# Moving the last eight gate transposes of a hybrid decoder from TensorE to VectorE, and shifting the attention's steps by a chunk

### What is the reference?

```python
def memory_attend(q_m, z_m, q_norm_g, mem_k, mem_v):
    ...
    p = jax.nn.softmax(s, axis=-1)
    o = jnp.einsum('bhsm,bmhd->bshd', p, mem_v.astype(jnp.float32)).reshape(bsz, seq, MEM_WIDTH)
    return (o * jax.nn.silu(z_m.astype(jnp.float32))).astype(q_m.dtype)

def odd_layer(h, norm_g, w_in, q_norm_c, k_norm_c, q_norm_m, w_out, mem_k, mem_v):
    p = rms_norm(h, norm_g) @ w_in
    cuts = [SB_WIDTH, 2 * SB_WIDTH, 3 * SB_WIDTH, 4 * SB_WIDTH, 4 * SB_WIDTH + MEM_WIDTH]
    q_c, k_c, v_c, z_c, q_m, z_m = jnp.split(p, cuts, axis=-1)
    ...
    o = stick_breaking_attention(q, k, heads(v_c)).reshape(bsz, seq, SB_WIDTH)
    o_c = (o * jax.nn.silu(z_c.astype(f32))).astype(h.dtype)
    o_m = memory_attend(q_m, z_m, q_norm_m, mem_k, mem_v)
    return jnp.concatenate([o_c, o_m], axis=-1) @ w_out
```

### What was edited?

The memory attention's gates in the odd layer (`zT` 32 to 39) are no longer transposed by TensorE and copied by ScalarE: two more groups of `zb`, four steps each, transpose them on VectorE straight into `mix`, and `zT` is placed three chunks after the first of the four. In the schedule of the stick-breaking attention, the four `sbT` of a group (a scaling on ScalarE) are half a chunk apart, where it was a quarter, and `sbo` of the first head of each group comes one chunk after its `sbc`, as in the other heads, where it was two. What follows in the group moves up by a chunk with it.

```diff
@@ -293,16 +293,18 @@
     for g in range(4):
-        s = [(("sbn", g), 5)] + [(("sbB", 8 * g + i), 1) for i in range(8)] + [(("sbT", h), .25) for h in range(4 * g, 4 * g + 4)]
+        s = [(("sbn", g), 5)] + [(("sbB", 8 * g + i), 1) for i in range(8)] + [(("sbT", h), .5) for h in range(4 * g, 4 * g + 4)]
         s += [("at", after(J_ODIN + 4 * g + 3)), (("tab", g), 0)]
         for h in range(4 * g, 4 * g + 4):
-            s += [(("sbz", h), 2), (("sbe", h), 1), (("zT", 16 + h), 0), (("sbc", h), 1 if h % 4 else 2), (("sbo", h), 0)]
+            s += [(("sbz", h), 2), (("sbe", h), 1), (("zT", 16 + h), 0), (("sbc", h), 1), (("sbo", h), 0)]
         p = stream(6, max(p, after(J_ODIN + 4 * g + 1)), s)
         stream(5, after(J_ODIN + 4 * g + 3) - 1, [(("zb", 4 * g + i), 1) for i in range(4)])
+    last_head = p
     p = stream(6, max(p + 1, after(J_ODIN + 17)), [(("mqs", 2), 1.5), (("mqs", 3), 1.5)]
                + [(("mqT", dt), .5) for dt in range(8, 16)])
-    stream(4, after(J_ODIN + 18), [(("zT", n), 1) for n in range(32, 36)])
-    stream(4, after(J_ODIN + 19) - 1, [(("zT", n), 1) for n in range(36, 40)])
+    for m, at in ((4, after(J_ODIN + 18) - 1), (5, max(after(J_ODIN + 19) - 1, int(last_head) + 1))):
+        stream(4, at, [(("zb", 4 * m + i), 1) for i in range(4)])
+        stream(4, at + 3, [(("zT", 16 + 4 * m + i), 1) for i in range(4)])
     p = stream(6, max(p, after(J_ODIN + 19)), attend(4))
@@ -1151,11 +1153,7 @@
                 elif n < 16:
                     sc.wait_ge(s_ow, 16)
-                elif n == 32:
-                    sc.wait_ge(s_xl, F_H)
-                elif n == 37:
-                    sc.wait_ge(s_sbW, 16)
-                if n < 16 or n >= 32:
+                if n < 16:
                     act(mix[:, kt, :], M[3][:, 0:S], ACT.Copy)
                     act(M[3][:, S:2 * S], M[3][:, 0:S], ACT.Tanh, scale=0.5).then_inc(s_zc, 1)
                     return
@@ -1584,11 +1582,13 @@
             def do_zb(i):
-                g, a = divmod(i, 4)
-                j, slot, _, kt = zsource(16 + 4 * g)
+                m, a = divmod(i, 4)
+                j, slot, _, kt = zsource(16 + 4 * m)
                 if a == 0:
                     ve.wait_ge(*evac_done(j))
-                    ve.wait_ge(s_xl, F_OM)
+                    ve.wait_ge(s_xl, F_OM if m < 4 else F_H)
+                    if m == 5:
+                        ve.wait_ge(s_sbW, 16)
                 src = proj[32 * a:32 * a + 32, slot, :, :].rearrange("p t (h n) -> p h t n", h=4)
@@ -1935,7 +1935,7 @@
             def do_zT(n):
-                if 16 <= n < 32:
+                if n >= 16:
                     return
```

### Where does the old version spend its time?

One profiled execution on the slowest core, in us unless ns is written; L12 is line 12 of the kernel. 1 busy time (PEld: TensorE's weight loads), 2 busy tenths in 40 slices (PEclk: granted clock), 3 DMA queues, 4 the chain that ended last, 5 costly groups with the idle time before them and its releaser, 6 DMA issues.

```text
span 1346.3 us, 18222 instructions
## 1 busy us (share of the span) xinstructions
PE 1336.6 (99%) x6829; PEld 1136.0 (84%) x6829; DVE 960.1 (71%) x1466; ACT 753.1 (56%) x1209; POOL 103.5 (8%) x104
## 2 busy tenths in 40 slices
PE   9999999999999999999999999999999999999998
PEld 8998899888888888888888888888888888888887
DVE  5557679898998988835656477688697787556663
ACT  6556623476346566755346455847757667665341
POOL 2000301003010000000000120020020200000000
PEclk9999999999999999999999999999999999999999
DMA  9655554555645855654454755465565565644652
GB/s 316 196 184 175 145 174 140 152 176 161 204 130 176 288 178 171 206 171 152 148 181 144 246 173 167 161 206 157 186 203 172 171 190 154 202 149 136 203 188 79
DMA packets 134513, 239.32 MB, mean 178 GB/s; under 512 B 13936, under 2 KB 19993, under 8 KB 134425
## 3 DMA queue, kind: packets, MB, share of 16 engines
q1 hardware_dynamic: 131705, 233.43, 55.1%
q10 hardware_dynamic: 2720, 4.72, 1.1%
HBM read 234.32 MB, written 3.80 MB: 177 GB/s over the span
## 4 chain that ended last, share of the span: by engine, by line
PE 76%; DVE 3%; issue 0%; POOL 0%; ACT 0%; DVEq 0%; POOLq 0%
PE job L1700 23%; PE job L1702 23%; PE job L1701 23%; PE mixer L1752 2%; DVE cvr L1533 1%; DVE wlo L1285 1%; PE mixer L1972 1%; PE mixer L1992 1%; PE mixer L2001 1%; PE mixer L2014 1%; PE mixer L1861 0%; PE mixer L2000 0%; PE mixer L2015 0%; PE mixer L1841 0%; DVE hid L1509 0%
## 5 line engine op out<-in xcount | busy, mean ns | idle before, releaser
L1700 PE MATMUL job<-whi,xhi 128*128 128x512 f32 x1536 | 615.9, 401 | 0.0
L1702 PE MATMUL job<-whi,xlo 128*128 128x512 f32 x1536 | 600.3, 391 | 0.0
L1701 PE MATMUL job<-wlo,xhi 128*128 128x512 f32 x1536 | 599.0, 390 | 0.0
L1285 DVE TENSOR_TENSOR wlo<-raw,whi 128x1024 fp32r<-128x1024 f32 x431 | 524.8, 1238 | 85.3 <-ACT whi L931 84.2
L931 ACT ACTIVATE whi<-raw 128x1024 fp32r<-128x1024 f32 x431 | 445.4, 1055 | 173.9 <-PE job L1702 128.3
L1702 PEld LDWEIGHTS job<-whi,xlo 128*128 128x128 f32 x1536 | 288.3, 188 | 61.8
L1701 PEld LDWEIGHTS job<-wlo,xhi 128*128 128x128 f32 x1536 | 289.2, 188 | 56.4
L1700 PEld LDWEIGHTS job<-whi,xhi 128*128 128x128 f32 x1536 | 288.8, 188 | 56.1
L1706 PE MATMUL job<-xhi,whi 128*128 128x256 f32 x376 | 109.1, 290 | 0.4 <-DVE xlo L1330 0.4
L1708 PE MATMUL job<-xhi,wlo 128*128 128x256 f32 x376 | 106.9, 284 | 0.0
L1707 PE MATMUL job<-xlo,whi 128*128 128x256 f32 x376 | 106.9, 284 | 0.0
(11 more groups left out here) (282 smaller groups left out, 1009.1 us busy)
## 6 DMA issues: line engine op xcount, KB each, us to landing
raw<-in_od_w_in_dram SPq DMA_DIRECT2D x160, 512.0 KB, 4.2
raw<-in_ev_w_in_dram SPq DMA_DIRECT2D x143, 512.0 KB, 4.1
raw<-in_ev_w_out_dram SPq DMA_DIRECT2D x48, 512.0 KB, 4.6
raw<-in_od_w_out_dram SPq DMA_DIRECT2D x48, 512.0 KB, 4.6
raw<-in_w_mem_kv_dram SPq DMA_DIRECT2D x32, 512.0 KB, 4.5
reg<-in_mem_dram ACTq DMA_DIRECT2D x4, 512.0 KB, 5.1
hid<-in_x_dram ACTq DMA_DIRECT2D x4, 512.0 KB, 8.7
hid<-in_x_dram SPq DMA_DIRECT2D x3, 512.0 KB, 8.8
```

Source lines behind the costliest of these rows:

```text
L1285: vec.tensor_tensor(wlo[:, c % RING, :, :], raw[:, c % RAWS, :, :], whi[:, c % RING, :, :].bitcast(F32), ALU.subtract).then_inc(s_lo, 1)
L1700: mm(out_, xh, hi, start=first, stop=False)
L1701: mm(out_, xh, lo, start=False, stop=False)
L1702: return mm(out_, xl, hi, start=False, stop=last)
```

### What were the times without the change?

| | |
|---|---|
| time, median of 3 runs | 1347.52 us (1345.34 to 1348.14) |
| the profiled execution's own time | 1348.14 us |
| its span | 1346.3 us |
| TensorE (PE) busy | 1336.6 us, 99% |
| VectorE (DVE) busy | 960.1 us, 71% |
| ScalarE (ACT) busy | 753.1 us, 56% |
| VectorE busy from 1190 to 1220 us | 21.28 of 30 us |
| granted TensorE clock | 0.999 |

### What happened to the run time?

Run time went up by 0.76%.

The changed kernel takes 1356.26 us (median; 1355.77 to 1357.27) against 1346.47 us before (median of four executions, one more than the three of the table above): 0.76% slower, ratio 1.0076, 95% interval 1.0063 to 1.0088. All 21 executions of the changed kernel on record have a median of 1356.29 us (1355.77 to 1360.87). The forecast was 1349.7 us, 8 times in 10 between 1345.8 and 1351.8. As a difference it was +2.2 us, counted from 1347.5; measured are +9.8 us.

A forecast was written before the change was run, and what follows sets the result against it. TensorE was taken to bound the kernel throughout the odd layer: 1347.5 - 1.8 (removed transposes) + 4.2 (four waits) gave about 1349.9, taken as 1349.7 us, 8 times in 10 between 1345.8 and 1351.8.

The forecast's parts named there:

- That TensorE bounds the kernel, and only removed matmuls and new waits count: Odd layer: TensorE is busy 99% of the span, so only matmuls taken off it and new waits put on it count.
- The gain of 1.8 us for 16 removed transposes (0.22 us a pair): Memory attention's gates: eight pairs of transposes between the job's matmuls leave TensorE, saving 0.22 us a pair, 1.8 us in all.
- Four waits at the first head of each group of four, 4.2 us: Stick-breaking attention: each first head's product, one chunk after its transposes, waits 0.8 us for VectorE's masked weights, plus about 0.2 us.
- That VectorE would be late without holding TensorE in the memory attention: VectorE takes 32 stream transposes, 14 us, was busy 21.28 of 30 us, and was expected late without making TensorE wait.

### Why was the prediction wrong?

**The main cause.** 8.7 us were lost between the memory attention's first score product and the end of the span (the stretch, below): 142.5 us before, 151.1 us after. The loss arose in the attention's first two heads, where TensorE waited 2.12, 3.32 and 1.01 us and ran at half clock behind those waits. The eight gates now finish about when the attention's products run, and they hold TensorE in two ways. The larger: the gate's tanh is kept in the PSUM bank that every second attention product writes, so the product waited until VectorE had finished the gate. With nothing changed but the tanh moved to SBUF, the kernel took 1349.97 us, not 1356.26, and the stretch was 6.8 us shorter, although VectorE came to the gate's last step just as late (18.3 us after the first score product in both). The smaller: the first tanh stood in ScalarE's queue ahead of the copy that the first product needs, and waited 6.25 us for VectorE's last block transpose. Placing the tanh one chunk later as well gave 1346.94 us and a stretch shorter by another 2.4 us.

**That TensorE bounds the kernel, and only removed matmuls and new waits count: right, but for the clock.** The differences between the kernels are found in TensorE's waits and restarts, its clock and its removed transposes.

**The gain of 1.8 us for 16 removed transposes (0.22 us a pair): right.** With the gates still on VectorE, but the tanh in SBUF, the last four tanh steps a chunk later and the stick-breaking attention's schedule as before, TensorE had none of the new waits and the kernel took 1343.51 us against 1345.60 before, 0.14% less (0.05% to 0.23%), or 1.9 us by the ratio. Between the same two matmuls around the eight pairs it was 1.96 us less, 0.24 us a pair. This also shows that VectorE's extra work holds TensorE nowhere by itself.

**Four waits at the first head of each group of four, 4.2 us: right in kind, somewhat too large.** TensorE stood still for 0.67 us at each. At the first, the product came 0.86 us late and the job's next matmul 0.95 us late, where 1.05 us had been reckoned. Putting this schedule alone back took 3.4 us off (1346.94 to 1343.51 us). Each group's weight product did meet VectorE's masking step where the timeline of before put it.

**That VectorE would be late without holding TensorE in the memory attention: wrong, and it decided the outcome.** The argument was that VectorE was busy for only 21.28 of 30 us there and that its weight splits run chunks ahead. Both are true, and no split was late: no matmul of a job waited from 700 us on. But the busy share says nothing of a chain through in-order queues. The step of gate 37 was not short of VectorE time in general: it stood behind the softmax steps of one head in VectorE's queue, and one of these waited 1.27 us for ScalarE's exponentials (until 1219.76 us). The gate's own chain (transpose on VectorE, tanh on ScalarE, multiplication on VectorE) was placed three chunks later for the last four gates, at the chunk of the attention's copy and products, and the prediction did not ask who waits for its end. In the kernel before, the gates had the same claim on the bank, but the last of them ahead of the product was done at 1213.53 us and the product started at 1216.43: 2.9 us of slack. In the changed kernel the gate ahead of it in the bank was done at 1222.05 us, and TensorE had been free for the product since 1218.87.

**The clock: not in the sum at all.** The two long waits, 2.12 and 3.32 us with one product between them, brought the granted clock from 1.00 to 0.50 (it fell at about 1219.3 us, 0.4 us into the second wait), and what followed ran at 0.43 us a matmul until 1226 us. Filling the two waits with idle matmuls left the product as late as it was and yet made the kernel faster, 1354.25 us against 1356.26, with the stretch 2.0 us shorter. So about 2 us of the slowdown are the clock's, paid on top of the waits. The four waits of 0.67 us left the clock at 1.00.

The parts add up: -1.9 (transposes) + 3.4 (first heads) + 2.4 (ScalarE's queue) + 6.8 (the bank, with the clock's 2.0 in it) = 10.7 us, against 9.8 us between the medians and 10.2 us by the ratio. The rest is no more than the kernel before itself moved between its two sets of executions (1346.47 and 1345.60 us). The last two parts, 9.2 us, are the 8.7 us of the stretch and the 0.5 us that its two removed pairs gave back. The forecast had terms for the first two parts alone, together +2.4 us against +1.5 us measured, and put the other two at nothing.

**Why the bank cannot simply be shared.** The tanh uses columns 256 to 511 of the bank and the product columns 0 to 255, so no byte is shared. The Trainium skill, PSUM — Partial Sum Buffer, section "PSUM bank collisions raise a hardware error", says that two engines must not be in one bank and quadrant (32 partitions) at the same time, whichever columns they touch. No run here shows a collision: dropping the wait while keeping the shared bank was not tried, and the tanh was given another place instead.

### What carries over to other kernels?

When steps are moved off a saturated engine, list for every moved step who waits for its end, true readers and users of the same buffer or bank alike, and compare its new time with theirs; a busy share of 70% on the receiving engine does not answer that. In an in-order queue, look at what stands behind the moved step as well: a tanh that waits 6 us holds the copy behind it. Price a wait of some microseconds on TensorE with the clock that it may cost.

### What did the runs show of the hardware?

In the one place where two waits, 2.12 and 3.32 us, stood about 1.1 us apart, the granted clock of an otherwise saturated TensorE was halved, 0.4 us into the second. With the same two points reached late but TensorE kept busy by idle matmuls (remaining waits 0.39 and 0.21 us), and with the 2.12 us wait alone, the clock of the stretch stayed at 1.00. A short wait costs more than its length too: 0.67 us of wait delayed the product by 0.86 us and the matmul of the job behind it by 0.95 us.
